# Decode values of the stick-breaking half as TensorE matmuls, and both halves in four column tiles

**Trace summary.** The page is one execution under the profiler, slowest core; times in us unless marked ns, Lnnn a source line. Parts: engine busy times, 40 slices in busy tenths (PEclk is TensorE's granted clock), DMA queues, the critical chain, the costliest instruction groups (busy, mean ns, idle before and its releaser), DMA issues. The chain is left out here.

```text
span 475.7 us, 7933 instructions; the slowest of 8 cores (463.0 to 475.7 us)
## 1 busy us (share of the span) xinstructions
PE 453.7 (95%) x3202; PEld 404.9 (85%) x3202; DVE 299.5 (63%) x424; ACT 222.6 (47%) x401; POOL 67.8 (14%) x78
## 2 busy tenths in 40 slices
PE   6999999989999996999999989998998999999997
PEld 5997999979889895997889878896668889999995
DVE  3893477667296482538465167467523988888885
ACT  4856362352263362247336126416304766666661
POOL 1034100000210022003591600520000000000000
PEclk9799999999999997899999999999999999999999
DMA  7844382410621534005122501658527799999801
GB/s 218 286 172 134 108 206 62 164 44 1 178 91 44 168 92 141 1 1 172 54 89 90 157 20 45 210 138 321 222 62 293 207 301 314 331 334 338 301 0 47
DMA packets 21047, 73.22 MB, mean 154 GB/s; under 512 B 3165, under 2 KB 3169, under 8 KB 21010
## 3 DMA queue, kind: packets, MB, share of 16 engines
q1 hardware_dynamic: 16018, 55.71, 36.3%
q0 software_dynamic: 4992, 16.99, 11.6%
HBM read 63.60 MB, written 9.09 MB: 153 GB/s over the span
## 5 line engine op out<-in xcount | busy, mean ns | idle before, releaser
L1199 PE MATMUL ps<-sb_w_hi,sb_h_hi 128*128 128x256 f32 (+3 forms) x288 | 83.9, 291 | 6.1 <-DVE sb_w_lo L863 3.3
L1200 PE MATMUL ps<-sb_w_lo,sb_h_hi 128*128 128x256 f32 (+3 forms) x288 | 82.2, 286 | 0.0
L1201 PE MATMUL ps<-sb_w_hi,sb_h_lo 128*128 128x256 f32 (+3 forms) x288 | 82.0, 285 | 0.0
L1199 PE MATMUL ps<-sb_h_hi,sb_w_hi 128*128 128x348 f32 (+1 forms) x192 | 63.5, 331 | 1.0 <-issue 1.0
L1682 PEld LDWEIGHTS ps<-sb_h,sb_late 128*128 128x128 f32 x512 | 61.6, 191 | 3.0 <-issue 0.9
L1200 PE MATMUL ps<-sb_h_lo,sb_w_hi 128*128 128x348 f32 (+1 forms) x192 | 63.0, 328 | 0.4 <-issue 0.4
L1682 PE MATMUL ps<-sb_h,sb_late 128*128 128x129 f32 x512 | 62.3, 274 | 0.8 <-ACT sb_h L1585 0.8
L1201 PE MATMUL ps<-sb_h_hi,sb_w_lo 128*128 128x348 f32 (+1 forms) x192 | 62.7, 327 | 0.0
L1199 PEld LDWEIGHTS ps<-sb_w_hi,sb_h_hi 128*128 128x128 f32 (+1 forms) x288 | 52.5, 182 | 10.4 <-issue 4.8
L1201 PEld LDWEIGHTS ps<-sb_w_hi,sb_h_lo 128*128 128x128 f32 (+1 forms) x288 | 52.6, 183 | 0.7
L1200 PEld LDWEIGHTS ps<-sb_w_lo,sb_h_hi 128*128 128x128 f32 (+1 forms) x288 | 52.5, 182 | 0.6
(11 more groups left out here) (257 smaller groups left out, 784.7 us busy)
## 6 DMA issues: line engine op xcount, KB each, us to landing
sb_late<-w_late SPq DMA_DIRECT2D x64, 512.0 KB, 6.4
sb_raw<-w_first SPq DMA_DIRECT2D x22, 512.0 KB, 8.1
k_out<-sb_k POOLq DMA_DIRECT2D x8, 520.5 KB, 5.4
v_out<-sb_v POOLq DMA_DIRECT2D x4, 1024.0 KB, 5.6
sb_raw<-w_late SPq DMA_DIRECT2D x8, 512.0 KB, 3.5
sb_raw<-x_all SPq DMA_DIRECT2D x4, 521.0 KB, 8.8
sb_v<-x_all SPq DMA_DIRECT2D x4, 521.0 KB, 13.8
sb_cache<-w_v SPq DMA_DIRECT2D x2, 528.0 KB, 9.2
```

The lines of the kernel that those rows point to most:

```text
L1199: pe.matmul(out, hi[0], hi[1], start=start, stop=False, skip_group_check=True)
L1200: pe.matmul(out, hi[0], lo[1], start=False, stop=False, skip_group_check=True)
L1201: return pe.matmul(out, lo[0], hi[1], start=False, stop=stop, skip_group_check=True)
```

**Old kernel.**

- median of 3 runs: 477.0 us (474.06 to 490.02)
- profiled execution: 477.44 us; span of its slowest core 475.7 us, of all cores 463.0 to 475.7
- TensorE matmul busy: 453.7 us (95%)
- TensorE weight load busy: 404.9 us (85%)
- VectorE busy: 299.5 us (63%)
- ScalarE busy: 222.6 us (47%)
- GpSimd busy: 67.8 us (14%), of it 20.1 in `weigh_pages`
- mean DMA rate: 154 GB/s

**Computes.**

```python
v_all = jnp.concatenate([gather_pages(cache_v[l], page_table).astype(v_new.dtype), v_new], axis=1)
...
return jnp.einsum('bhqk,bkhd->bqhd', a.astype(v.dtype), v)      # stick_breaking: 8 heads of 64
...
return jnp.einsum('bhqk,bkhd->bqhd', p.astype(v.dtype), v)      # forgetting_attn: 8 heads of 64
```

**Patch.** GpSimd's `weigh_pages` is gone. The job `dec_pages` exists for both halves; half 0 runs at n = 8 behind the key projection of pair 5. Each page's matmul takes the weights of four pages (32 columns) and writes the 32 PSUM partitions of its column tile, `page % 4`; only the 8 rows of its own page are of use in it. VectorE multiplies the 128 x 512 result with a mask (times 1/sum for half 1) that keeps each tile's own rows and each row's own head, and `dec_out` sums over 128 partitions in both halves.

```diff
-    8: key_jobs(5),
+    8: key_jobs(5) + [("dec_pages", 0)],
...
-BEFORE_VALUES = {13: [("dec_shift",)] + out_jobs(3), 14: [("dec_pages",)], 15: out_jobs(7)}
+BEFORE_VALUES = {13: [("dec_shift",)] + out_jobs(3), 14: [("dec_pages", 1)], 15: out_jobs(7)}
...
+            for tile in range(TILES):
+                rows, at = slice(tile * TILE, (tile + 1) * TILE), tile * (TILE + H_FOX)
+                dve.tensor_copy(b["own_head"][rows, :], b["ident"][rows, at:at + H_FOX])
...
-            if n == 8:
-                pool.wait_ge(s["dec_w"], 1)
-                weigh_pages(pool, b, s)
...
-def decoded(b):
-
-    return b["q_spread"][0:H_FOX, :]
+def page_sums(b, half):
+
+    return b["q_spread"][:, :] if half else cache_slot(b, 0)
...
-                dve.wait_ge(s["dec_rden"], 1)
-                dve.tensor_tensor(split(decoded(b)), split(bank[0:H_FOX, :]),
-                                  b["dec_rden"][0:H_FOX, :].unsqueeze(2).broadcast_to([H_FOX, H_FOX, HD]), ALU.mult).then_inc(done, 1)
+                half = job[1]
+                if half:
+                    dve.wait_ge(s["dec_rden"], 1)
+                dve.tensor_tensor(split(page_sums(b, half)), split(bank), b["dec_rden" if half else "own_head"][:, :].unsqueeze(2).broadcast_to([P, H_FOX, HD]),
+                                  ALU.mult).then_inc(done, 1)
...
-                pe.wait_ge(s["dec_e"], 1)
-                out = bank[0:H_FOX, :]
+                half = job[1]
+                pe.wait_ge(s["dec_e" if half else "dec_w"], 1)
+                weights = b["dec_t"] if half else b["dec_s"][:, 0]
                 for page in range(PAGES):
-                    slot, count = unit_arrived(("v", 1, page))
+                    slot, count = unit_arrived(("v", half, page))
+                    tile = page % TILES
                     pe.wait_ge(s["cache_in"][slot], count)
-                    pe.matmul(out, b["dec_t"][:, page, :], cache_slot(b, slot), start=(page == 0), stop=False, skip_group_check=True)
...
+                    last = pe.matmul(bank[tile * TILE:(tile + 1) * TILE, :],
+                              flat(weights[:, page - tile:page - tile + TILES, :]), cache_slot(b, slot),
+                              start=(page < TILES), stop=(page >= TILES), skip_group_check=True)
```

More of the change, by code:

```diff
@@ L58 @@
 LAST = 13
+TILE = 32
+TILES = P // TILE
 Z_BANK, TURN_BANKS, OUT_BANK, JOB_BANKS = 0, (3, 7), 4, (5, 6)
@@ L240, in cache_slot @@
     return b["a"][:, (slot - CACHE) * (D // 2):(slot - CACHE + 1) * (D // 2)]
[L243 to L258, removed]
 def page_logs(b):
@@ L331, in attention_phase @@
         dec_own=m.buf("dec_own", SB_PAIRS), dec_mx=m.buf("dec_mx", H_FOX), dec_m8=m.buf("dec_m8", 1),
-        dec_m=m.buf("dec_m", H_FOX), after=m.buf("after", 2, PAGES, H_FOX), dec_den=m.buf("dec_den", 2, H_FOX), dec_rden=m.buf("dec_rden", H_FOX), new_w=m.buf("new_w", H_FOX))
+        dec_m=m.buf("dec_m", H_FOX), after=m.buf("after", 2, PAGES, H_FOX), dec_den=m.buf("dec_den", 2, H_FOX), dec_rden=m.buf("dec_rden", H_FOX), new_w=m.buf("new_w", H_FOX), own_head=m.buf("own_head", H_FOX))
     b |= dict(o_sq=b["q"][:, 0:SB_PAIRS, :], on=b["q"][:, 0:SB_PAIRS, :])
@@ L339, in attention_phase @@
              "qs_hi qs_lo own_in front_v front_moved decay_zero ramp masks o_sq2 o_part o_root on "
-             "rows cache_prod after dec_k weighed page_sum dec_exp dec_cap dec_log "
+             "rows cache_prod after dec_k dec_exp dec_cap dec_log "
              "dec_sp dec_w own_prod dec_mx dec_e dec_part dec_m dec_scaled dec_rden new_w on_fox").split()
@@ L431, in _ @@
             dve.memset(f(b["sel"][:, :]), 0.0).then_inc(s["copied"], 1)
+            dve.memset(b["own_head"][:, :], 0.0).then_inc(s["copied"], 1)
             dve.memset(b["norm"][:, T:], 0.0)
-            dve.wait_ge(s["copied"], 2)
+            dve.wait_ge(s["copied"], 3)
             dve.memset(b["blockones"][0:HD, 0:HD], 1.0)
@@ L917, in empty @@
                 dve.wait_ge(s["dec_scaled"], 1)
-                dve.tensor_tensor(b["dec_rden"][0:H_FOX, :], den[0:H_FOX, 1], b["ident"][0:H_FOX, 0:H_FOX], ALU.mult
-                                  ).then_inc(s["dec_rden"], 1)
+                dve.tensor_tensor(b["dec_rden"][:, :], den[:, 1], b["own_head"][:, :], ALU.mult).then_inc(s["dec_rden"], 1)
             elif kind == "dec_pages":
                 split = lambda x: x.rearrange("p (h d) -> p h d", d=HD)
-                dve.wait_ge(s["dec_rden"], 1)
-                dve.tensor_tensor(split(decoded(b)), split(bank[0:H_FOX, :]),
-                                  b["dec_rden"][0:H_FOX, :].unsqueeze(2).broadcast_to([H_FOX, H_FOX, HD]), ALU.mult).then_inc(done, 1)
+                half = job[1]
[3 more added lines that the diff above has]
+                                  ALU.mult).then_inc(done, 1)
             elif kind == "O":
@@ L970, in _ @@
         dve.tensor_scalar(b["qk_gain"][:, 0:1], b["qk_gain"][:, 0:1], SCALE, None, ALU.mult)
-        dve.wait_ge(s["copied"], 4)
+        dve.wait_ge(s["copied"], 5)
         dve.tensor_scalar(b["rows_f"][:, 2, :], b["page_f"][:, :], float(PAGE), b["part"][:, :], ALU.mult, ALU.add
                           ).then_inc(s["copied"], 1)
-        dve.wait_ge(s["copied"], 5)
+        dve.wait_ge(s["copied"], 6)
         dve.tensor_scalar(b["rows_f"][:, 0, :], b["rows_f"][:, 2, :], 2.0, None, ALU.mult)
@@ L978, in _ @@
                           ).then_inc(s["copied"], 1)
-        dve.wait_ge(s["copied"], 6)
+        dve.wait_ge(s["copied"], 7)
         dve.tensor_copy(b["rows"][:, :, :], b["rows_f"][:, 0:2, :]).then_inc(s["rows"], 1)
@@ L1182, in _ @@
         normalise(15)
-        empty(("dec_pages",))
+        empty(("dec_pages", 1))
         empty(("O", 5))
@@ L1310, in run @@
                 half = job[1]
[L1311 to L1315, removed]
+                pe.wait_ge(s["dve_empty"], emptied(("dec_pages", half)))
+                sums = page_sums(b, half)
                 for a in range(SB_PAIRS):
-                    last = pe.matmul(bank[:, a:a + 1], sums[:, a * P:(a + 1) * P], b["ones"][0:H_FOX if half else P, 0:1],
+                    last = pe.matmul(bank[:, a:a + 1], sums[:, a * P:(a + 1) * P], b["ones"][:, 0:1],
                                      start=(a == 0), stop=True, skip_group_check=True)
             elif kind == "dec_pages":
-                pe.wait_ge(s["dec_e"], 1)
-                out = bank[0:H_FOX, :]
+                half = job[1]
+                pe.wait_ge(s["dec_e" if half else "dec_w"], 1)
+                weights = b["dec_t"] if half else b["dec_s"][:, 0]
                 for page in range(PAGES):
-                    slot, count = unit_arrived(("v", 1, page))
+                    slot, count = unit_arrived(("v", half, page))
+                    tile = page % TILES
                     pe.wait_ge(s["cache_in"][slot], count)
-                    pe.matmul(out, b["dec_t"][:, page, :], cache_slot(b, slot), start=(page == 0), stop=False, skip_group_check=True)
-                pe.wait_ge(s["new_w"], 1)
-                for g in range(2):
-                    last = pe.matmul(out[:, g * GW:(g + 1) * GW], b["new_w"][0:META + 1, :], b["v"][0:META + 1, g, NBLK - 1, :],
+                    last = pe.matmul(bank[tile * TILE:(tile + 1) * TILE, :],
+                              flat(weights[:, page - tile:page - tile + TILES, :]), cache_slot(b, slot),
+                              start=(page < TILES), stop=(page >= TILES), skip_group_check=True)
+                if half:
+                    pe.wait_ge(s["new_w"], 1)
+                for g in range(2) if half else ():
+                    last = pe.matmul(bank[0:H_FOX, g * GW:(g + 1) * GW], b["new_w"][0:META + 1, :], b["v"][0:META + 1, g, NBLK - 1, :],
                                      start=False, stop=True, skip_group_check=True)
```

**Predicted.** The prediction took TensorE to bound the kernel at both places. The two halves' net of +0.9 us and at most 0.9 back from VectorE's relief summed to about 0, perhaps -0.3, giving 476.7 us, range 472.5 to 482.5.

**After the run.** New time over old: 0.9928, so faster.

| | before | after |
|---|---|---|
| median of 20 runs | 475.13 us | 471.74 us |
| lowest | 472.28 us | 467.5 us |
| profiled execution | 477.44 us | 475.11 us |
| span of its slowest core | 475.7 us | 473.4 us |
| TensorE matmul busy | 453.7 us | 450.2 us |

The ratio of after to before is 0.9928, 95% interval 0.9900 to 0.9955: a gain of about 3.4 us, 0.7%. It is smaller than 2% but clear of the noise.

A forecast was written before the change was run, and what follows sets the result against it.

The forecast's parts named there:

- TensorE's queue sets the end at both places: TensorE bounds 219 to 262 and 338 to 346 us; its added or removed work reaches the end almost in full.
- Half 1's pages cost 6.9 us before: Half 1's 16 page matmuls take 0.43 us each; without overlap half 0 adds the same, net +6.9 us.
- this rival: The column tiles do not overlap at all in either half; the kernel takes 483.5 us; no separate chance given.
- only the second pass of a page can overlap the first of the next: In each half's page matmuls on TensorE, order leaves nine steps of 0.43 us in place of sixteen, 3.9 us a half.
- the prediction's net for the two halves: Page matmuls of both halves on TensorE after the change, less half 1's before: 7.7 - 6.9 = +0.9 us.
- The rival, full overlap: Four tiles overlap fully in both halves' page matmuls, 1.7 us each, net -3.4, kernel 473.5 us; one chance in four.
- VectorE, freed of GpSimd, may give back up to 0.9 us: From 219 to 262 us, VectorE regains about 1.7 us on two splits; TensorE's idle time caps the return at 0.9 us.

**Why the prediction was wrong.**

The main cause of the outcome is that the four column tiles of TensorE work side by side, each through its own sequence of matmuls. Eight pages of values take 1.85 us on TensorE in tiles, against 6.97 us without. Half 1 therefore gives back 5.2 us of TensorE's time, half 0, new on this engine, costs 1.8, and the sum of -3.4 us is the measured step from 475.13 to 471.74 us (ratio 0.9928, 0.9900 to 0.9955). TensorE was busy 42.1 of 43 us and 8 of 8 us in the two places, and the whole of it arrived in the end time.

- *TensorE's queue sets the end at both places; GpSimd's work does not.* Right. In the kernel before, with GpSimd's page work cut from fifteen operations to one, TensorE's stretch around half 0's pages, from the second query spread to the sum over partitions, took 57.7 us as before, and the whole 0.9972 (0.9922 to 1.0022) of the time.
- *Half 1's pages cost 6.9 us before, and would cost the same for half 0 without overlap.* Right: with both halves on TensorE and no tiles, half 0's pages took 6.96 us, and that stretch became 7.0 us longer than before. (From 477.0 us, +6.9 makes 483.9 and not the 483.5 that was named for this rival; nothing else hangs on it.)
- *Of the matmuls only the second pass of a page can overlap the first of the next, because matmuls start in program order, so nine steps of 0.43 us, 3.9 us a half.* This is the step that failed. A page's float32 matmul does run as two passes into one tile, one behind the other. But the passes of other tiles do not queue behind them: the 16 matmuls of a half started in four bunches of four, 0.43 us apart, four steps and not nine, 1.85 us a half. When pages 0 and 1, 2 and 3, and so on were given the same tile, the eight pages still took 1.87 us, and page 6 started 0.04 us behind page 0. Each tile works off its own matmuls, and program order between tiles does not hold them up. So the prediction's net for the two halves, +0.9 us, was -3.4.
- *The rival, full overlap, -3.4 us and 473.5 us, one chance in four.* That was the outcome, in its mechanism and in its -3.4 us; the 473.5 us missed by the starting point alone. By the rule of the Trainium skill, "TensorEngine Tiling (Array Packing)", section Key Properties, different tiles can run weight loads and matmuls in parallel; this case's trace agrees, with four matmuls started within 0.04 us of each other. The prediction cited the rule and then set against it an order that no row showed.
- *VectorE, freed of GpSimd, may give back up to 0.9 us.* It gave nothing. Its two splits took 2.35 us in place of 4.13, and it then waited 1.03 us for TensorE, which had no idle time to win back: 42.08 of 43 us busy before, 42.09 after.
- *476.7 us, with a range of 472.5 to 482.5 us.* Two errors add up here. The forecast began from 477.0 us, the median of three executions of before; twenty gave 475.13. Of the 5 us between 476.7 and the measured 471.74, 1.9 are this starting point and 3.1 are the change itself, forecast at -0.3 and measured at -3.4. Either error alone would have stayed inside the range: -3.4 from 477.0 us gives 473.6, and -0.3 from 475.13 gives 474.8. Together they went 0.8 us below its lower end.
- *Term by term:* the two halves were put at +0.9 and came to -3.4; VectorE's relief was put at up to -0.9 and came to nothing. The second error hid part of the first.

Half 0's move is a cost that the tiles of half 1 pay for: with tiles in half 1 alone and GpSimd left with its pages, the kernel took 468.7 us against 475.82 of before (0.9864, 0.9815 to 0.9914), and the whole change beside it 471.91 us (0.9909, 0.9868 to 0.9951). The two intervals overlap. On cores with a granted clock of 0.99 or more the median spans are 459.5 us with tiles in half 1 alone, 461.0 with the whole change and 464.5 before, and the stretch of TensorE around half 0 is 57.7, 59.5 and 57.7 us.

**What to carry to other kernels.**

Matmuls with few weight columns and the same contraction over 128 partitions, here 8 columns of weights against 512 of values, are worth spreading over the four column tiles: 16 float32 passes fell from 16 steps to 4. The padding to 32 columns and the useless rows show no cost in TensorE's steps (0.43 us with 8 columns and with 32), and a mask in the copy out of PSUM removes them. Before moving work to the engine that sets the pace, ask what it costs there even at its new price: the pages of half 0 cost the kernel no time on GpSimd (57.7 us around them with GpSimd's work and without), and 1.8 us on TensorE.

**What the runs showed of the hardware that was not expected.**

TensorE starts matmuls of different column tiles out of program order. With pages paired in one tile, the matmul of page 6 into tile 3, twelve passes down the program, started at 231.01 us, 0.04 us after page 0's at 230.97, and ahead of the second pass of page 0, in the next bunch at 231.42 us. The four starts of a bunch lay 0.04 us apart from first to last there, and 0.02 us where the pages go round the tiles: it looks as if the matmuls come in program order, and those whose tile is taken are passed over. That reading is argued from the two distances and was not tested further. The Trainium skill, "TensorE: Matmul & The Clock Gate", Part 3, says in its list of what overlaps that matmuls keep program order in start and end. This trace differs for the starts, and the measurement decides; the ends in it are modelled, so nothing is said of them.

Four streams of 128 partitions by 512 float32 values, one for each tile, also did not slow each other: the step between bunches is 0.43 us with four matmuls in it, as it was with one.
